# All eight attention gates made in the state-space stage, and the first slices of the branch projection spread over the last attention units

### Which function is being tuned?

```python
z_ssm, xbc, dt_raw, q, k, v, f_raw, z_att, g_ssm, g_att = jnp.split(proj, _offsets(IN_SPLITS), axis=-1)
...
o = _forgetting_attention(heads(q), heads(k), heads(v), log_f)   # 16 heads of 64, query blocks of 128
y_att = (o.astype(f32) * jax.nn.silu(z_att.astype(f32))).astype(x.dtype)
p_ssm = jnp.einsum('ble,ed->bld', y_ssm, w_branch_ssm)
p_att = jnp.einsum('ble,ed->bld', y_att, w_branch_att)
merged = jax.nn.sigmoid(g_ssm) * p_ssm + jax.nn.sigmoid(g_att) * p_att
out = jnp.einsum('bld,de->ble', merged, w_out)
return x + _rmsnorm(out, post_g)
```

### What does the change do?

All eight gates are made in the state-space stage: 2, 3 and 3 in its first three groups instead of 2, 2 and 2, and the store of gates in SBUF has four slots instead of six (gate_slot gives i % 4 then, and gate i + 4 is read back when tile i of wba is done). The dense tiles of attention become 28 with the last za tile apart; that one runs in unit 30 and uses bank 6, once the last turned v has been read from it. Tiles 0 and 1 of wba are cut up: slices 0 to 2 run in units 28 and 29, slices 3 to 5 in units 31 and 32, and slices 6 and 7 behind them as before. Before, units 28 and 29 held a gate tile each, unit 30 the last za tile, and units 31 and 32 six slices of wba each.

```diff
--- before.py
+++ after.py
@@ -21,8 +21,8 @@
 HPG = HS // G
 NP_ = HS // 2
 ATT_UNITS = NP_ * NT
-SG = 6
-EARLY_GATES = (2, 2, 2)
+SG = 4
+EARLY_GATES = (2, 3, 3)
 
 OUT_HOMES = ((2, "raw"), (3, "raw"), (3, "high"), (4, "raw"), (4, "high"), (5, "raw"), (5, "high"), (6, "high"))
 NEG = -1.0e30
@@ -392,18 +392,26 @@
             fill += qkv2(i + 1) if i + 1 < NP_ else gates
             fill.append(tile("za", i))
         fill = [t._replace(bank=(n + 1) % 2) for n, t in enumerate(fill)]
-        assert len(fill) < ATT_UNITS
+        last_za = fill.pop()._replace(bank=6)
+        assert len(fill) == ATT_UNITS - NT
         tail = [tile("wba", mt, mov="b", bank=mt % 2) for mt in range(KD)]
         self.add(("t_rows", 0), ("t_mask", 0), ("gates_back",))
         for u in range(ATT_UNITS + 2):
             self.add(*att_group(u))
             q = self.dense(fill[:1]) if fill else []
             fill = fill[1:]
-            if u == ATT_UNITS - 1:
+            if u == ATT_UNITS - 4:
+                gated = self.dense([last_za])
                 two = [self.dense([t]) for t in tail[:2]]
-                q = two[0][:6]
+                q = two[0][:3]
+            elif u == ATT_UNITS - 3:
+                q = two[1][:3]
+            elif u == ATT_UNITS - 2:
+                q = gated
+            elif u == ATT_UNITS - 1:
+                q = two[0][3:6]
             elif u == ATT_UNITS:
-                q = two[1][:6]
+                q = two[1][3:6]
             if u < ATT_UNITS:
                 if q:
                     self.add(*q.pop(0))
@@ -847,6 +855,8 @@
                     pe.wait_ge(name, value)
                 if t.kind == "gate" and t.i < 2:
                     pe.wait_ge("rows_ready", 1)
+                if t.kind == "za" and t.i == NP_ - 1:
+                    pe.wait_ge("v_kept", NP_)
             first_k, last_k, k = k == 0, k == t.nk - 1, slices(t)[k]
             moving_ready(n, t, k)
             hi_k, lo_k = w_hi[q][:, k * t.n:(k + 1) * t.n], w_lo[s][:, k * t.n:(k + 1) * t.n]
```

### What does the profiler show before the change?

One profiled execution on the slowest core, in us unless ns is written; L12 is line 12 of the kernel. 1 busy time (PEld: TensorE's weight loads), 2 busy tenths in 40 slices (PEclk: granted clock), 3 DMA queues, 4 the chain that ended last, 5 costly groups with the idle time before them and its releaser, 6 DMA issues.

```text
span 1440.2 us, 17887 instructions
## 1 busy us (share of the span) xinstructions
PE 1379.2 (96%) x7291; PEld 1114.6 (77%) x7291; DVE 724.3 (50%) x1346; ACT 578.7 (40%) x886; POOL 66.8 (5%) x88
## 2 busy tenths in 40 slices
PE   5999998998999999999999889999999999999998
PEld 4687786786878888888888768888887777777787
DVE  2757443733544333333345773776654555555552
ACT  3642324232333232222233545465424556556431
POOL 3003001300000000000001000000000000000000
PEclk9999999998999999999999999999999999999999
DMA  9343334231613333333333323333234233232411
GB/s 356 87 123 98 103 103 132 76 94 42 222 51 106 100 103 88 102 90 99 94 90 94 96 76 117 95 118 111 73 103 132 84 90 90 74 88 84 144 66 44
DMA packets 215948, 148.99 MB, mean 103 GB/s; under 512 B 8101, under 2 KB 202898, under 8 KB 215354
## 3 DMA queue, kind: packets, MB, share of 16 engines
q1 hardware_dynamic: 210544, 133.48, 31.6%
q10 hardware_dynamic: 5322, 14.36, 2.8%
HBM read 144.07 MB, written 3.75 MB: 103 GB/s over the span
## 4 chain that ended last, share of the span: by engine, by line
PE 85%; DVE 8%; ACT 5%; issue 1%; ACTq 1%; DMA 0%; POOL 0%; DVEq 0%
PE bank L854 23%; PE bank L856 22%; PE bank L855 22%; PE bank L1147 2%; PE bank L1167 2%; PE bank L892 2%; DVE w_lo L1699 1%; PE bank L1006 1%; PE bank L1019 1%; PE bank L1156 1%; ACT w_hi L1258 1%; DVE s_st L1766 1%; PE bank L1193 1%; PE bank L1191 1%; PE bank L1192 1%
## 5 line engine op out<-in xcount | busy, mean ns | idle before, releaser
L1699 DVE TENSOR_TENSOR w_lo<-raw,w_hi 128x1024 fp32r<-128x1024 f32 (+2 forms) x194 | 236.2, 1220 | 359.8 <-ACT w_hi L1258 358.7
L854 PE MATMUL bank<-a_hi,w_hi 128*128 128x512 f32 (+2 forms) x752 | 304.9, 405 | 6.8 <-DVE a_lo L1689 3.1
L855 PE MATMUL bank<-a_lo,w_hi 128*128 128x512 f32 (+2 forms) x752 | 297.0, 395 | 0.0
L856 PE MATMUL bank<-a_hi,w_lo 128*128 128x512 f32 (+2 forms) x752 | 297.0, 395 | 0.0
L854 PE MATMUL bank<-b_hi,w_hi 128*128 128x512 f32 x608 | 246.5, 405 | 13.8 <-DVE s_st L1766 10.3
L856 PE MATMUL bank<-b_hi,w_lo 128*128 128x512 f32 x608 | 239.7, 394 | 0.0
L855 PE MATMUL bank<-b_lo,w_hi 128*128 128x512 f32 x608 | 239.6, 394 | 0.0
L1258 ACT ACTIVATE w_hi<-raw 128x1024 fp32r<-128x1024 f32 (+2 forms) x194 | 200.2, 1035 | 83.0 <-PE bank L856 73.3
L854 PEld LDWEIGHTS bank<-a_hi,w_hi 128*128 128x128 f32 (+2 forms) x752 | 142.4, 189 | 43.3 <-issue 12.1
L856 PEld LDWEIGHTS bank<-a_hi,w_lo 128*128 128x128 f32 (+2 forms) x752 | 142.2, 189 | 32.3 <-issue 0.3
L855 PEld LDWEIGHTS bank<-a_lo,w_hi 128*128 128x128 f32 (+2 forms) x752 | 142.4, 189 | 28.6 <-issue 0.5
(11 more groups left out here) (366 smaller groups left out, 1675.0 us busy)
## 6 DMA issues: line engine op xcount, KB each, us to landing
raw<-in_w_in SPq DMA_DIRECT2D x100, 512.0 KB, 3.7
raw<-in_w_ada SPq DMA_DIRECT2D x24, 512.0 KB, 4.0
raw<-in_w_gate SPq DMA_DIRECT2D x22, 512.0 KB, 3.7
raw<-in_w_up SPq DMA_DIRECT2D x22, 512.0 KB, 3.7
early<-in_w_ada SPq DMA_DIRECT2D x16, 512.0 KB, 11.2
raw<-in_w_down SPq DMA_DIRECT2D x16, 448.0 KB, 3.5
raw<-in_w_out SPq DMA_DIRECT2D x8, 512.0 KB, 4.0
late<-in_w_ada SPq DMA_DIRECT2D x8, 512.0 KB, 8.2
```

The lines of the kernel that those rows point to most:

```text
L854: mm(o, hi_k, x_hi, start=t.start and first_k, stop=False)
L855: mm(o, hi_k, x_lo, start=False, stop=False)
L856: last = mm(o, lo_k, x_hi, start=False, stop=t.stop and last_k)
L1699: tt(w_lo[s][:, 0:size], raw[s][:, 0:size], w_hi[q][:, 0:size].bitcast(F32), ALU.subtract).then_inc(ev("w_split"), 1)
```

### What were the times without the change?

| | before |
|---|---|
| median of 3 runs | 1435.22 us (1435.08 to 1437.21) |
| profiled execution, its time | 1441.42 us |
| its span | 1440.2 us |
| TensorE (PE) busy | 1379.2 us, 96% |
| VectorE (DVE) busy | 724.3 us, 50% |
| ScalarE (ACT) busy | 578.7 us, 40% |
| share of TensorE in the chain that ended last | 85% |
| weight split on VectorE (L1699), mean | 1220 ns, 194 times |

### Faster or slower?

The kernel needs nearly the same time, 0.37% more.

The kernel after is slower: over 19 runs of each its median is 1445.96 us (1439.11 to 1448.52) against 1440.62 us (1434.77 to 1443.77) for the kernel before, a ratio of 1.0037 with a 95% interval of 1.0022 to 1.0052. On a time of 1435 to 1441 us that is +5.3 us (3.2 to 7.5). The 19 runs of each kernel form two groups some 6 us apart, 7 in the lower and 12 in the upper (1434.8 to 1437.2 and 1440.4 to 1443.8 us before, 1439.1 to 1442.2 and 1444.6 to 1448.5 us after), and the first three runs of the kernel before, with their 1435.22 us, all lie in its lower one, so only the ratio tells of the change. The profiled executions can't be compared by their spans either (1440.2 us before, 1439.3 us after): the first group of the state-space stage ends 6.4 us earlier in the trace of after, ahead of every changed step.

A forecast was written before the change was run, and what follows sets the result against it. TensorE was taken to set the time. New idle time in units 28, 29 and 31, 1.0 + 1.9 + 1.4 = 4.3 us, less 0.5 us, made about +3.6 us after some overlap: 1438.8 us, range 1435.0 to 1441.5.

The forecast's parts named there:

- The state-space stage has no idle time to take the gates: State-space stage: two gate tiles, about 11 us of TensorE work, cost there what they cost before; thinner interleaving recovers at best 0.5 us.
- Extra stores and reloads lie off the path: Storing and reloading two more gates was claimed to lie off the path; no time was counted for it.
- Unit 28 loses 1.0 us, unit 29 1.9, unit 31 1.4: Attention units left with 9 dense matmuls (2.1 us) wait bare for their probabilities: 4.3 us of new idle time together.
- Unit 30 keeps a full tile, so it loses nothing: Attention unit 30 keeps a full dense tile; no new idle time was counted for it.
- after some overlap: Closing allowance on the sum of 4.3 us new idle time less 0.5 us, giving about +3.6 us.
- The way to a faster kernel: Dense slices fill hidden state-space gaps, short units' chains quicken without ScalarE's table switch: about 1431 us; faster by over 0.2%: 0.09.

### Why was the prediction right in its direction and short in its size?

The prediction was 1438.8 us on a time before of 1435.22 us, thus +3.6 us; measured were +5.3 us (ratio 1.0037, 1.0022 to 1.0052). The direction and the mechanism held, and the chance of slower by over 0.2% was put highest. The measured median of 1445.96 us lies above the range of 1435.0 to 1441.5 us for two reasons: 1.7 us of the difference were missing, and the kernel before, too, had its median 5.4 us higher in the 19 runs than in the first three.

The main cause of the measured outcome: work that covered waits was moved to a stage with nothing to cover. Two gate tiles, 10.9 us of matmuls, left attention units 28 and 29 for the state-space stage, where they cost 10.3 us; the units that they left gave back only 5.0 us of the 10.9, because units 28, 29 and 31 then waited for their own softmax on VectorE and ScalarE and because TensorE's clock fell to 0.50 behind the longest of those waits. Putting 30 useless matmuls (6.8 us) into units 28 and 29 restored their lengths to 0.01 us and cost only 2.6 us in the trace.

- The state-space stage has no idle time to take the gates. Right: it grew by 10.32 us for 10.9 us of matmuls. The prediction gave it back 0.5 us at best, and it gave back 0.6; but an execution with the stage of before took 0.64 us longer in it, so the runs can't size this term, and that it came out so close is in part luck. ScalarE waits for the stores of gates for 8.7 us in four waits there (5.6 us in two before), and TensorE is none the longer for it.
- Extra stores and reloads lie off the path. Right: the stretch behind attention took 50.1 us before and after, and with the matmuls of units 28 and 29 restored by padding, and all eight gates still coming back from DRAM, these units and unit 30 took exactly the time of before.
- Unit 28 loses 1.0 us, unit 29 1.9, unit 31 1.4. Right: 0.99, 1.82 and 1.53 us. A unit's chain was read from the end of its scores to the end of its second scaling, the weight split that no longer ran ahead was taken off, and the dense matmuls left were subtracted. The waits in the trace are shorter, 0.56, 1.42 and 1.11 us, each some 0.4 us under the loss: the broken stream also lost the overlap of its matmuls, as unit 28 shows. There the start of the last dense matmul lies 0.24 us before the turn in the kernel before and 0.39 us without the wait in the kernel after (0.95 less 0.56), and from turn to product it is 0.31 and 0.56 us.
- Unit 30 keeps a full tile, so it loses nothing. This is the step that failed. It took 9.31 us where it had taken 7.76, without a wait of its own: the granted clock fell to 0.50 after the waits of 0.56, 1.25 and 0.17 us ahead of it. The prediction took the cost of an idle stretch to end with it. With 9 useless matmuls in unit 29, which remove the longest wait, unit 30 took 7.76 us again and the stretch from the state-space stage to the output took 1.4 us less than without them; a second trace of each kernel gave the same (7.76 against 9.33 us, and 1.7 us less). This term of 1.55 us is nearly all of the 1.7 us that were missing.
- The deduction "after some overlap", 0.2 us (the sum gives 3.8), had no row behind it and nothing answers to it.
- The way to a faster kernel (hidden gaps between the small matmuls of the state-space stage, and shorter chains without the switch of ScalarE's table) gave little: 0.6 us of the first at most, and unit 29's chain lost the table load but still took 4.05 us, from the end of the scores at 1325.65 to the end of the second scaling at 1329.70, where 4.3 us were assumed. The load was never on the path. VectorE first makes the gated output of the pair before and only then the row maximum; from the start of that output to the end of the second scaling it took 4.62 us with the load (1324.78 to 1329.40, kernel before) and 4.64 us without it (1325.06 to 1329.70, kernel after). In the kernel before, ScalarE had loaded its table by 1327.42 us, and VectorE had the statistics of the row ready at 1327.52:

```profile
1326.14 1.28 ACT L1532 ACT_TABLE_LOAD   x1
1327.31 0.21 DVE L2027 TENSOR_SCALAR t_stat<-t_stat 128x1 f32<-128x1 f32 x1
1327.55 0.51 ACT L1532 ACTIVATE t_S<-t_S,t_stat 128x256 f32<-128x256 f32 x1
```

The other part of the change, spreading six slices over units 28 and 29, helps: without it, with the gates moved all the same, the kernel was at 1.0057 (1.0037 to 1.0077) of before, and the stretch from the state-space stage to the output took 524.26 us, not 520.86. It just can't replace what was taken away, since it has six slices for sixteen places. And where slices go matters: with the gates left in attention and six slices put behind it instead, the cover lost in units 31 and 32 (1.5 us) was used again on the wait of 1.29 us for the last pair's output, and the time was that of before (0.9998, 0.9984 to 1.0012). The kernel after leaves that wait bare.

What the runs leave open: whether the clock falls in unit 30 in every execution of the kernel after. Two traces of it show the fall, but the other timed runs have no trace. The timed runs don't show the price of the fall by themselves either: with 9 useless matmuls in unit 29 the ratio was 1.0034 (1.0018 to 1.0050), not clear of the 1.0037.

### What carries over to other kernels?

A busy share near 100% doesn't tell what a tile is worth. In the kernel before, TensorE was busy for 199.31 of 200 us from 860 to 1060 us and for 291.49 of 294 us from 1060 to 1354 us, but the two tiles cost 10.3 us in the stage that got them and gave back only 5.0 us in the one that lost them. So count, for each unit whose result takes a fixed time on other engines, the length of that chain against the independent work beside it, and move work only out of units that keep enough. When a unit falls short, look in the trace whether the clock falls behind the bare wait, and add what it takes from the full unit behind it (here 1.55 us). And a few useless instructions in the suspected place are a cheap test: if they cost less than their own time (here 2.6 us for 6.8 us of matmuls), the place was waiting. Compare traces from a mark ahead of the first changed step: here 6.4 us of difference had arisen before it, more than the effect.

### What did the runs show of the hardware that was not expected?

TensorE's granted clock fell behind waits that the prediction had counted at their own length only. In the trace of the kernel after, TensorE waited 0.56 us and, some 5 us later, 1.25 and 0.17 us (it was busy for 0.65 of 2.00 us from 1328 to 1330). The clock then read 0.57 from 1331.0 to 1331.5 us, 0.50 to 1334.0 and 0.52 to 1334.5, with the engine fully busy, and the 24 dense matmuls of unit 30 took from 1331.55 to 1338.47 us (6.9 us), against 5.6 us (1331.17 to 1336.75) in the kernel before, at 1.00. In the second trace of the kernel after it read 0.73 from 1330.5 to 1331.0 us, 0.50 to 1334.0 and 0.86 to 1334.5, behind the same three waits. With nothing spread, the waits were 2.83 and 2.99 us, and it read 0.50 from 1330 to 1340 us.

It stayed at 1.00 behind 0.56 us alone, in unit 28 of the two traces with 9 useless matmuls in unit 29; behind 0.90 or 0.91 and then 0.21 us, in unit 31 of the six traces where that unit has 9 dense matmuls; and behind the wait of 1.28 or 1.29 us for a_lo, in the seven traces that have it. Adding work saved time here: 2.05 us of useless matmuls cost 0.2 us in their own unit (5.77 against 5.54 us) and gave 1.55 us in the next.

TensorE's clock also fell where the trace shows no wait. From 94 to 102 us both kernels are still ahead of every changed step and TensorE is busy for 8.00 of 8.00 us, but the granted clock was 0.57 in the trace of the kernel before and 1.00 in that of the kernel after:

```profile
94.00:102.00 8.00, 8.00 (x30) 6.81 (x29) 1.88 (x11) 4.36 (x10) 2.59 (x2) 0.57 0.29 86
```

```profile
94.00:102.00 8.00, 8.00 (x49) 6.30 (x50) 4.90 (x15) 3.53 (x9) 1.68 (x1) 1.00 0.32 91
```

In the trace of the kernel before, TensorE ran 16 matmuls of a single column from 91.12 us, 8 of 256 columns from 92.89, 3 dense ones from 93.46 and 8 more of a single column from 94.28, with no wait from 60 us on. The next 8 of a single column began at 95.12 and took 1.85 us, where the 8 before them took 0.98; the clock read 0.80 from 95.0 to 95.1 us and 0.50 from 95.1 to 95.2, and it was back at 1.00 by 101.9. The kernel after ran the same sequence from 88.99 us with the clock at 1.00 and its last 8 in 1.03 us. From the start of those 8 to the end of the 21 dense matmuls behind them it took 8.94 us before (95.12 to 104.06) and 5.80 us after (92.95 to 98.75), so some 3 us were lost. Over all eight traces, whose kernels have the same steps up to there, the clock from 94 to 102 us was 0.57 to 0.70 in five and 1.00 in three. The two traces of the kernel after agree (1.00), and so do the two with 9 useless matmuls in unit 29, which both have the fall (0.59 and 0.70). What decides it is not shown.

How much of the fall in unit 30 is owed to the waits, and how much to the short turns and products around them, isn't shown: the useless matmuls put dense work in the place of the longest wait, and that was enough.
